# A two-layer hybrid trunk: expert weights begin in other ring slots, two experts swap turns, the bias mask moves to VectorE

## The diff under test

Four edits. The first 20 expert units of a stage go to the 12 split slots first and then to the 8 raw slots (before: raw first). In the plan, the batch of places 4 and 5 runs the S item before the D item. The mask is added to the attention bias by VectorE, between its splits of dense units, and no longer by GpSimd. The first turn of expert products waits for the first half of the gathered tokens, and from its third step on for the second half.

```diff
 MAIN = Plan([[("S", 0, (0,), (1,))],
              [("P", 0, (14, 15)), ("D", 0, (2,))],
              [("P", 0, (12, 13)), ("D", 0, (3,))],
-             [("D", 0, (4,)), ("S", 0, (5,))],
+             [("S", 0, (5,)), ("D", 0, (4,))],
              [("P", 0, (10, 11)), ("S", 0, (6,), (7,))],
              [("S", 0, (8,), (9,))]])
@@ ring_plan
     def experts(L, raws, n_split):
-        begin = [(s, None) for s in raws]
+        begin = []
         for n in range(n_split - SPL, n_split):
             begin += [(RAW + n % SPL, ("split", n)), (RAW + SPL + n % SPL, ("split", n))]
+        begin += [(s, None) for s in raws]
@@ program, gpsimd
             for h in range(HEADS):
                 load_bias(h)
-            eng.wait_ge(small_in, 48)
-            for h in range(HEADS):
-                eng.wait_ge(bias_in[h], 64)
-                full = bias[:, h].rearrange("p t (r c) -> p (t r) c", r=ROWS)
-                mask = cst[:, C_MASK:C_MASK + GRID_W].unsqueeze(1).broadcast_to([P, NT * ROWS, GRID_W])
-                nc.gpsimd.tensor_tensor(full, full, mask, ALU.add).then_inc(bias_masked, 1)
             for v in range(2, 5):
                 mod_move(v)
@@ program, vector
+            def mask_bias(h):
+                if h == 0:
+                    eng.wait_ge(small_in, 48)
+                eng.wait_ge(bias_in[h], 64)
+                full = bias[:, h].rearrange("p t (r c) -> p (t r) c", r=ROWS)
+                mask = cst[:, C_MASK:C_MASK + GRID_W].unsqueeze(1).broadcast_to([P, NT * ROWS, GRID_W])
+                V.tensor_tensor(full, full, mask, ALU.add).then_inc(bias_masked, 1)
+
             def upto(k):
                 while nw[0] < k:
                     if FIRST[todo[0]][0] == "mod":
                         mod_add(todo.pop(0))
                         continue
+                    for h in MASK_AT.get(nw[0], ()):
+                        mask_bias(h)
                     rest_dense(todo.pop(0), nw[0])
@@ program, tensor, first_two
-                            if s == 0:
+                            if it.batch == 0 and s % 2 == 0 and s < 4:
+                                p.wait(eng, "g_taken", ready[0] - 1 + s // 2)
+                            elif s == 0:
                                 p.wait(eng, "g_taken", ready[it.batch])
@@
+MASK_AT = {8: (0, 1, 2), 9: (3, 4), 10: (5,), 12: (6,), 14: (7,)}
```

## The computation

```python
for i in range(DEPTH):                       # 2 layers, 256 tokens, D = 1024
    mx = silu(c) @ w_mod[i] + b_mod[i]       # six vectors of 1024: sh1, sc1, g1, sh2, sc2, g2
    hx = modulate(rms_norm(x, norm1_g[i]), sh1, sc1)
    if i == 0:                               # projection (3072 columns), 8 heads of neighbourhood
        y = even_mixer(hx, hc, ...)          # attention (+ position bias), gated convolution, out-projection
    else:
        y = conformer_conv(hx, ...)          # pw1, 31-tap depthwise convolution, layer norm, pw2
    x = x + g1 * y
    h = modulate(rms_norm(x, norm2_g[i]), sh2, sc2)
    gates = route(h)                         # 16 experts, top 2 of one group
    for e in range(16):
        out += gates[:, e:e+1] * ((silu(h @ w1[e]) * (h @ w3[e])) @ w2[e])
    x = x + g2 * out
return rms_norm(x, final_g)
```

## Baseline

| | |
|---|---|
| time, median of 3 runs | 907.45 us (906.88 to 909.03) |
| the profiled execution: its own time | 907.71 us |
| its span | 905.8 us |
| granted TensorE clock, mean | 0.961 |
| busy: PE, DVE, ACT, POOL | 833.9, 406.6, 241.3, 93.1 us |
| HBM read | 291.77 MB |
| chain that ended last | PE 66%, DMA 17%, DVE 8% |
| expert units (`ring<-in_moe_w`) | 384 loads of 512 KB, 11.7 us from issue to landing |
| PE products with w1, w3 (L2016) | 255.3 us |
| PE products with w2 (L2041) | 121.8 us |
| DVE remainder of a dense unit (L1106, 128x1024) | 66.6 us, 1219 ns each |

### Its profile

The page is one execution under the profiler, slowest core; times in us unless marked ns, Lnnn a source line. Parts: engine busy times, 40 slices in busy tenths (PEclk is TensorE's granted clock), DMA queues, the critical chain, the costliest instruction groups (busy, mean ns, idle before and its releaser), DMA issues.

```text
span 905.8 us, 16815 instructions
## 1 busy us (share of the span) xinstructions
PE 833.9 (92%) x6940; PEld 520.8 (57%) x6940; DVE 406.6 (45%) x674; ACT 241.3 (27%) x449; POOL 93.1 (10%) x162
## 2 busy tenths in 40 slices
PE   5898999999999799999996999989899899998994
PEld 2588995596646355553543887467555355453541
DVE  0468998737422222332336643466622232332334
ACT  3742435613211011111103523343111111110112
POOL 4184000012000000000000254100000000000000
PEclk9999999997999799999997999999999899999998
DMA  9999996848999999989997986596999999989993
GB/s 357 367 259 295 333 355 192 289 164 286 368 392 397 392 397 391 389 274 399 394 398 294 328 240 184 172 382 225 385 391 397 389 398 393 392 304 393 392 397 131
DMA packets 142158, 300.59 MB, mean 332 GB/s; under 512 B 12576, under 2 KB 43584, under 8 KB 142072
## 3 DMA queue, kind: packets, MB, share of 16 engines
q1 hardware_dynamic: 135360, 286.53, 87.5%
q0 software_dynamic: 6384, 12.76, 4.9%
q10 hardware_dynamic: 328, 0.11, 0.0%
HBM read 291.77 MB, written 2.92 MB: 325 GB/s over the span
## 4 chain that ended last, share of the span: by engine, by line
PE 66%; DMA 17%; DVE 8%; issue 3%; ACT 3%; SPq 2%; DVEq 0%; ACTq 0%
PE ps L2016 20%; DMA ring<-in_moe_w 11%; PE ps L2041 11%; PE ps L1969 4%; DMA ring<-in_w_mod 4%; PE ps L2106 3%; PE ps L1939 3%; DMA ring<-in_na_w_in 2%; PE ps L1940 2%; PE ps L1620 2%; PE ps L2132 2%; PE ps L2134 2%; PE ps L2133 2%; SPq L621 2%; DVE wlo L1106 2%
## 5 line engine op out<-in xcount | busy, mean ns | idle before, releaser
L2016 PE MATMUL ps<-ring,xg 128*64 128x256 f32 (+1 forms) x2432 | 255.3, 394 | 11.1 <-DMA ring<-in_moe_w 9.7
L2016 PEld LDWEIGHTS ps<-ring,xg 128*64 128x64 f32 (+1 forms) x2432 | 134.3, 130 | 103.2 <-issue 41.2
L1475 DVE SCALAR_TENSOR_TENSOR xres<-ps,gs,xres 128x512 f32<-128x512 f32 x128 | 90.0, 747 | 188.4 <-PE ps L1969 188.4
L2041 PE MATMUL ps<-ring,hidT 128*64 128x512 f32 (+1 forms) x608 | 121.8, 607 | 7.5 <-DMA ring<-in_moe_w 6.7
L2041 PEld LDWEIGHTS ps<-ring,hidT 128*64 128x64 f32 (+1 forms) x608 | 33.0, 129 | 76.6 <-issue 63.2
L1106 DVE TENSOR_TENSOR wlo<-ring,whi 128x1024 fp32r<-128x1024 f32 x56 | 66.6, 1219 | 12.8 <-ACT whi L807 12.8
L807 ACT CAST whi<-ring 128x1024 fp32r<-128x1024 f32 x56 | 56.8, 1045 | 53.0 <-DMA ring<-in_na_w_in 37.0
L1459 DVE TENSOR_TENSOR yg<-ps,g2keep 128x512 f32<-128x512 f32 x32 | 21.5, 689 | 82.7 <-PE ps L2041 82.7
L1620 PE MATMUL ps<-ring,pair 128*32 128x256 f32 x576 | 45.6, 436 | 12.6 <-DMA ring<-in_w_mod 7.7
L974 ACT COPY xg<-ps 128x384 f32<-128x384 f32 (+2 forms) x44 | 20.7, 470 | 130.7 <-PE ps L1940 130.7
L1939 PE MATMUL ps<-pick,hthi 128*128 128x192 f32 (+1 forms) x192 | 50.3, 302 | 0.0
(11 more groups left out here) (265 smaller groups left out, 1323.7 us busy)
## 6 DMA issues: line engine op xcount, KB each, us to landing
ring<-in_moe_w SPq DMA_DIRECT2D x384, 512.0 KB, 11.7
ring<-in_w_mod SPq DMA_DIRECT2D x96, 512.0 KB, 7.3
ring<-in_na_w_in SPq DMA_DIRECT2D x24, 512.0 KB, 8.7
ring<-in_cf_pw_w SPq DMA_DIRECT2D x24, 512.0 KB, 8.4
ring<-in_ab_w_out SPq DMA_DIRECT2D x8, 512.0 KB, 4.9
mods<-mod_scratch POOLq DMA_DIRECT2D x8, 512.0 KB, 7.1
urep<-uT SPq DMA_DIRECT2D x64, 35.5 KB, 3.5
urep<-uT POOLq DMA_DIRECT2D x64, 35.5 KB, 3.4
```

The source lines that it names most:

```text
L1475: V.scalar_tensor_tensor(out=dst, in0=ps[:, plan.spread_banks(m, i)[half], :], scalar=gs[:, t, place:place + 1], in1=dst, op0=ALU.mult, op ...
L2016: ins = T.matmul(ps[lo:lo + width, BW[a], c0:c0 + 2 * P], tile[:, k, o:o + width], raw[:, p.slot(u), w0:w0 + 2 * P], start=(q == 0 and kk ...
L2041: ins = T.matmul(ps[lo:lo + width, BY[a], :], hidT[:, a, o:o + width], raw[:, p.slot(u), half * HALF:(half + 1) * HALF], start=(q == 0), s ...
```

## Forecast, written ahead of the run

The weight stream and PE were taken to bound the expert stages in turn. Terms 7 + 4.5 + 2 + 1 + 1 = 15.5 us, shaded for contention to 13 us, gave 894.5 us, range 886 to 904.

## On the chip

Change in run time: -1.4%.

The kernel takes 894.49 us (median, 890.41 to 896.21), beside 907.16 us for the kernel before on the same chip. The ratio is 0.9857, with a 95% interval of 0.9821 to 0.9892: 12.7 us faster, clear of the noise. The profiled execution has a span of 893.6 us.

The account below looks back on a forecast made before the run.

Parts of the forecast that it names:

- The early start of the stream: Expert stages: split slots come free during the projection, so weights load sooner; 7 us first layer, 4.5 us second.
- the lead of the stream in the second layer: Second expert stage: ring full early, unit 20 issued at about 233 us, a 6 us lead; less slack, 4.5 us.
- The order of the items: Expert stages: one S item between the two D items spreads PE's longest stretch; 1 us a layer.
- The attention bias masks: Until 140 us: masks hold VectorE 10 us, cost about 5 us on it; of net 5 us, 1 us gained.
- That little of it reaches the end: 80 to 140 us: PE is nearly always busy, so of the masks' net 5 us only 1 us reaches the end.
- The half wait: First turn of expert products, starting on half the gathered tokens; 0.5 us a layer.
- Contention of early weights with the modulation broadcasts: Early expert weights against modulation broadcasts: the 15.5 us sum was shaded to 13 us for it.
- The way to slower: Masks delay VectorE until 140 us, broadcasts wait at both stage starts, PE-bound stretches swallow the lead; 912 us, slower 0.07.

## Afterwards

### Why the total came out right while its terms were wrong

The main cause of the gain is that TensorE (PE) waits less for expert weights, 7.8 us instead of 16.4 us in the profiled executions, as the weight stream starts earlier and is held up less. That has two parts of about equal size: the order in which ring slots are first filled gave 5.8 us alone and the order of two experts 7.3 us alone, and both together 10.6 us of the 12.7 us (894.49 beside 907.16). The prediction gave nearly all to the first. Its 13 us came out by luck, as two large errors cancelled.

- **The early start of the stream, by loading the first expert units into the split slots: predicted 7 us in the first layer and 4.5 us in the second; measured 5.8 us together.** With the slot order changed alone the kernel took 901.1 beside 907.0 us. Changed in the first expert stage only it gained 4.5 us (2.2 to 6.9), in the second only 0.3 us, within the uncertainty of 2.2 us. The step that failed is the lead of the stream in the second layer. The prediction took the time between a full ring before (about 240 us) and the first slot freed (233 us) as a lead of 6 us, and valued it at 4.5 us in the second layer. In the first layer that is near what is seen: the 28th expert unit lands 5.4 us earlier, counted from PE's first expert product (4.3 us earlier in the changed kernel), and the experts take 6.4 us less. In the second it lands only 2.1 us earlier and the experts take 1.4 us less. There 13 of the first 20 units had landed at that product before (11 in the first layer), and with the early start the ring is full ahead of it. The stream then stands still until slots come free, one after the other: it moves 221 instead of 399 GB/s in the next 10 us. In the profiled execution a second routing of 27.4 us instead of 23.4, at a low clock, took away more than was left.
- **The order of the items, the expert of place 5 ahead of that of place 4: predicted 1 us a layer; measured 7.3 us together (4.4 to 9.5).** With it changed alone the kernel took 899.7 beside 907.0 us. This step failed too: the prediction saw one long stretch of PE spread out, and missed what that stretch does to the stream. A D item is two turns of products for one expert's weights, so two D items in a row fill the ring and hold the stream up: 7.1 us of it are lost at 380 to 410 us before, 2.9 us with an S item (one expert, one turn) between them, and 5.6 and 1.2 us in the second stage. A P item, two experts in one turn, comes soon after and needs 24 units for one turn; PE waited for them before, busy for 7.8 of 10 us at 420 to 430 us, and is busy throughout with the new order. 4.2 and 4.4 us of the stream come back, and the stages are 4.8 and 4.9 us shorter from the last gain product to their end. 3.1 us of the 4.8 us came with a routing at a higher clock, so the second stage, where the routing is as before and the experts alone are 4.8 us shorter, is the cleaner proof.
- **The attention bias masks, moved from GpSimd to VectorE: predicted 1 us; measured none that can be told.** Moved alone they gave 908.3 beside 907.0 us, ratio 0.9992 to 1.0032. That GpSimd holds VectorE up was right: two products take 12.1 us beside the masks and 1.3 us each without. The Trainium skill, page "SBUF — State Buffer", section "SBUF: two separate sides", says that a VectorE instruction with two inputs in SBUF and a GpSimd instruction that reads SBUF exclude each other by a lock on a shared port pair, which is held for a whole instruction. The trace agrees that VectorE is blocked and not merely slowed, but the block spans more than one instruction: one product is 10.75 us long and ends 1.1 us after the last of eight masks of 1.4 us each. That little of it reaches the end was also right: PE is busy for 10.0 of 10 us in each window from 80 to 120 us, either way.
- **The half wait, the first turn of products starting on half of the gathered tokens: predicted 0.5 us a layer; not run alone.** With all four edits the kernel took 894.5 us beside 907.2, without the masks and the half wait 896.4 beside 907.0; the intervals of the ratios overlap. PE's waits for the gathered tokens (0.7 us in each stage before) are gone from the trace, and that is all that is shown.
- **Contention of early weights with the modulation broadcasts: predicted 2.5 us lost; seen, its cost not isolated.** With the slot order alone, and with slot and item order, VectorE waits 2.1 us for the gain vector ahead of the second routing. The stretch that holds this wait is no longer for it (134.5 and 134.6 us, before 134.4), but the routing behind it takes 27.4 and 28.9 us instead of 23.4, with the clock at 0.50 for 15 us of it. In the changed kernel that wait is absent and the second routing takes 24.3 us. The three stretches outside the experts that grew there (first routing, middle, second routing) cost 1.6 + 1.4 + 0.9 us; how much of this is contention and how much the clock's luck stays open.
- **The way to slower** (masks delay VectorE, broadcasts wait, PE swallows the lead) did not happen as a whole: the masks cost nothing that can be told, and where most of the early lead was lost, in the second stage, the order of the items still gave its 4 to 5 us.

### What to carry to other kernels

In a kernel that streams weights through a ring, look for the windows in which the transfer rate drops while the compute engine is full: nothing waits there, but those bytes are what it waits for one or two items later. Put items with much work per byte apart, so that the ring is full for less time. Starting a stream earlier pays only until the ring is full at the moment its reader starts; count the bytes still missing then, and take off what the stream loses while it waits for the first slots. A prediction is checked term by term: each edit alone, as a right total can hide two wrong terms.

### What the runs showed of the hardware

- The routing stretch before the first experts does the same work in all eight kernels, and it took 21.8 to 26.6 us. With 21.9 us the granted clock from 215 to 235 us was 0.87, with 25.0 us 0.67, and with 26.6 us 0.51; so one profiled execution tells nothing of 4 us here. The clock is not all of it: another execution took 24.0 us at 0.83. After PE had idled in parts of the routing, gather products (which pick the experts' tokens) were spaced by 0.21 us at the low clock and by 0.11 us at the high one, and the change came 2.5 us into the gather in the kernel before and only after its end in the changed kernel. The Trainium skill, page "TensorE: Matmul & The Clock Gate", section "What's actually happening", states that the array runs at 1.2 GHz after idling and at 2.4 GHz once it has been kept busy, and that the number of slow products at a kernel's start varies between runs. The traces agree with the two levels, and the number of slow products varies here in the middle of a kernel as well.
- A wait of 2.1 us on the broadcast of a vector came with a routing of 27.4 us instead of 23.4, with the clock at 0.50 for 15 us. That the idling at the wait brought the clock down is likely from the order of events, and no run here isolates it.
